# Two heads' value products in one step, a second gate and up pair by blocks, and a seventh Fourier half ahead of the norm, in a hybrid encoder layer on eight cores

## The chip, the cores and the metric

The kernel runs as one program on the 8 NeuronCores of one Trainium2 chip. Every core computes the output of its own 8 of the 64 grid columns, for both request groups, and needs nothing from the others. The time is that of the slowest core, in microseconds (us) on the device, from launch to end.

## The reference, cut to what matters

```python
h = rmsnorm(x, g_attn) * (1 + scale1) + shift1
u, q, k, v = split(h @ w_in)               # fourier u | q | k | v, 512 columns each
f_out = fourier_mix(u, w_fmix)             # Re(2-D DFT), then a 128x128 map per group
a_out = neighbourhood_attention(q, k, v)   # 8 heads of 64, p = softmax(s), out = p @ v
mix = concat([rmsnorm(f_out, g_fout), rmsnorm(a_out, g_aout)]) @ w_o
x = x + gate1 * mix
h2 = rmsnorm(x, g_ffn) * (1 + scale2) + shift2
x = x + gate2 * ((silu(h2 @ w_gate) * (h2 @ w_up)) @ w_down)     # D_FF = 2816
```

x is (512, 1024) for the prompt and (1024, 1024) for the sample. All is in float32. A core owns 128 tokens of the sample and 64 of the prompt (192 columns in what follows), and holds the keys around them (384 and 192).

## The kernel before, in words

Five instruction streams, one for each engine, are written out by hand and meet at semaphores. SyncE (SP) issues every weight load, in order; its queue stands still while it waits. A weight unit is 128 x 1024 float32. ScalarE (ACT) rounds it to a high part (`hi_w`, L487), VectorE (DVE) or GpSimd (POOL) subtracts it for a low part (`lo_w`, L737; L480), and TensorE (PE) makes each product of high and low parts with two or three matmuls. `SPLIT_AT` and `SPLIT_O` say in which step ACT and DVE take which unit. Units 16 to 23 are the output map (`UO`), from 24 on come gate and up in turn (`UG`), so that units 24 and 25 are the first pair of gate and up, 26 and 27 the second.

**Attention** runs in 12 works w (`STEPS`): for each of four pairs of heads j the sample of the first head (i = 0), of the second (i = 1), and the prompt of both (i = 2). Work w is spread over steps s of one loop on each engine: scores one step ahead on PE, the biased minimum on DVE and the exponential on ACT in step w, the division on DVE in step w + 1, the turn of p by PE (`turn_p`) and its copy to `pt` by ACT in step w + 2, the value product (`attend`) on PE and the copy of its result to `mix` on ACT in step w + 3. `pt` has two buffers: ACT's copy for work w waits until `a_summed` says that the value product of work w - 2 is over. All value products write one bank (`AV_BANK`), so `attend` also waits for the copy before it (`a_ready`, counted by `copies_a`). For i < 2 a value product is three matmuls with 64 stationary columns, in array columns 0 to 63 or 64 to 127. Each float32 matmul is two records of the trace.

Into these steps PE also puts the conditioning products (`ada_unit`, L1031), the Fourier input products (`fourier_u`, L1232, in steps 0 to 7), the Fourier maps (`fourier_map`, L1295) and from step 12 on the Fourier halves of the output map (`out_mix(o, 0)`). The last `fourier_u` frees four weight slots: SP's loads of units 21 to 24 wait for it.

**After the attention** its last squares are summed on PE (L1271), ACT takes the root (`root_mix(1)`), DVE inverts, scales the attention half (L934), and ACT and DVE split it again. While this goes on PE makes Fourier halves up to `AHEAD`. Then follow the attention halves `out_mix(o, 1)`, and per o a chain on ACT and DVE: the new x (`own`), its h2 in two parts (L683, L952), its squares (L677). The first gate and up pair follows block by block (k) as h2 comes, with the sums of squares `x1_sums(k)` between, then the other 21 pairs one after the other.

The names and lines that the change touches: `copies_a` L326, `AHEAD` L372, ACT's copies of the value products L649 to L661, `attend` L1249 to L1266, the step loop's call of it L1309, the block loop of gate and up with the loop over the other pairs behind it, from L1352 on.

## Time and profile before

| what | value |
|---|---|
| runs | 396.99, 381.82, 379.53 us; median 381.82 us |
| profiled execution | 379.13 us, span of its slowest core (7) 377.0 us |
| spans of the eight cores | 374.3 to 377.0 us |
| granted TensorE clock | 0.999 to 1.000 on all cores |
| busy, core 7 | PE 356.9 us, DVE 246.9, ACT 211.6, POOL 59.9 |

The span runs from the first to the last instruction of a core; the profiled execution's own time is 2.1 us longer. An engine that is busy to 95% has little to give back but the work itself, and its few gaps; where the gaps are, and who ends them, is in the waits and the timeline.

### The profile page before, as it was taken

The page shows a single profiled execution, that of the slowest core. Times are in us where ns is not written, and L with a number is a line of the kernel's source. Part 1 is how long each engine was busy: PE and PEld are TensorE (multiplying, and loading weights), DVE is VectorE, ACT ScalarE, POOL GpSimd, SP SyncE. Part 2 cuts the span into 40 slices and gives each one's busy share as a digit, 9 for nine tenths or more (in the row PEclk, how much of TensorE's full clock was granted, in tenths as well). Part 3 has the DMA queues.
Part 4 walks back from the last instruction along what each step waited for, and adds up shares of the span by engine and source line. Part 5 has one row for each costly group of instructions (what it writes and reads, how often), then busy time and mean ns, then how long its engine had stood idle before and what let it go on. Part 6 is the DMA issues. An engine that isn't in the chain of part 4 may idle for free.

```text
span 377.0 us, 6131 instructions; the slowest of 8 cores (374.3 to 377.0 us)
## 1 busy us (share of the span) xinstructions
PE 356.9 (95%) x2396; PEld 317.5 (84%) x2396; DVE 246.9 (66%) x466; ACT 211.6 (56%) x406; POOL 59.9 (16%) x52
## 2 busy tenths in 40 slices
PE   0899897999999999999999979999999999999996
PEld 0897577788777777677779979999999999999996
DVE  3694109526896835943466999877777778597812
ACT  4792139731812338555695678666666666476200
POOL 0000000196203900000000002432222220000000
PEclk9999999999999999999999999999999999999999
DMA  7999994893498668875751758877877777839200
GB/s 210 314 335 334 342 328 166 230 321 147 170 296 297 214 218 273 273 242 212 229 218 57 231 216 226 250 217 233 232 226 231 231 220 226 228 107 341 101 12 21
DMA packets 21052, 84.62 MB, mean 224 GB/s; under 512 B 2448, under 2 KB 4128, under 8 KB 17824
## 3 DMA queue, kind: packets, MB, share of 16 engines
q1 hardware_dynamic: 20688, 81.98, 68.3%
q0 software_dynamic: 336, 2.26, 2.1%
q8 instruction: 19, 0.31, 0.4%
q14 instruction: 9, 0.07, 0.1%
HBM read 83.44 MB, written 0.79 MB: 223 GB/s over the span
## 4 chain that ended last, share of the span: by engine, by line
PE 75%; DMA 9%; DVE 5%; ACT 4%; SPq 4%; issue 2%; DVEq 0%; ACTq 0%
PE bank L1134 29%; PE bank L1136 12%; DMA ada<-in_w_ada 7%; PE bank L1126 7%; PE bank L1193 6%; PE bank L1031 5%; PE bank L1232 4%; PE bank L1081 3%; SPq L388 2%; PE bank L1133 2%; DMA w_raw<-in_weights 2%; SPq L380 2%; DVE w_lo L737 2%; ACT m L540 1%; ACT w_hi L487 1%
## 5 line engine op out<-in xcount | busy, mean ns | idle before, releaser
L737 DVE TENSOR_TENSOR w_lo<-w_raw,w_hi 128x1024 fp32r<-128x1024 f32 x80 | 97.4, 1246 | 28.1 <-ACT w_hi L487 28.1
L1134 PE MATMUL bank<-h,w_hi 128*128 128x388 f32 (+1 forms) x384 | 111.2, 361 | 1.0 <-DVE h L952 1.0
L487 ACT ACTIVATE w_hi<-w_raw 128x1024 fp32r<-128x1024 f32 x90 | 91.1, 1049 | 12.4 <-DMA w_raw<-in_weights 12.3
L1136 PE MATMUL bank<-h,w_lo 128*128 128x194 f32 (+1 forms) x336 | 84.6, 252 | 0.0
L1134 PEld LDWEIGHTS bank<-h,w_hi 128*128 128x128 f32 x384 | 69.1, 189 | 2.1 <-DVE h L952 1.3
L1136 PEld LDWEIGHTS bank<-h,w_lo 128*128 128x128 f32 x336 | 64.1, 191 | 0.0
L480 POOL TENSOR_TENSOR w_lo<-w_raw,w_hi 128x1024 fp32r<-128x1024 f32 x10 | 26.0, 2602 | 152.8 <-ACT w_hi L487 152.8
L1134 PE MATMUL bank<-act_hl,w_hi 128*128 128x384 f32 x176 | 50.0, 358 | 0.0
L1136 PE MATMUL bank<-act_hl,w_lo 128*128 128x192 f32 x168 | 42.1, 250 | 0.0
L1134 PEld LDWEIGHTS bank<-act_hl,w_hi 128*128 128x128 f32 x176 | 32.5, 188 | 0.0
L1136 PEld LDWEIGHTS bank<-act_hl,w_lo 128*128 128x128 f32 x168 | 32.1, 191 | 0.0
L706 ACT ACTIVATE gu_tmp<-bank 128x388 f32<-128x388 f32 x22 | 10.9, 495 | 30.8 <-PE bank L1134 30.8
L1058 PE MATMUL bank<-ts_hi,x_hi 128*128 128x256 f32 x64 | 18.3, 308 | 10.0 <-DVE ts_hi L782 8.8
L1031 PE MATMUL bank<-ada,silu_pad 128*32 128x512 f32 x192 | 25.6, 604 | 1.4 <-DMA ada<-in_w_ada 1.3
L457 POOL TENSOR_SCALAR hf<-hf,coef 128x256 f32<-128x256 f32 (+1 forms) x16 | 14.3, 913 | 72.2 <-DVE hf L355 72.2
L998 DVE TENSOR_TENSOR gu<-bank,gu_tmp 128x388 f32<-128x388 f32 x22 | 12.3, 561 | 19.6 <-ACT gu_tmp L706 19.5
L1126 PE MATMUL bank<-h,w_hi 128*128 128x288 f32 x128 | 22.9, 300 | 1.4 <-DVE h L823 1.4
L1058 PEld LDWEIGHTS bank<-ts_hi,x_hi 128*128 128x128 f32 x64 | 12.7, 211 | 11.8 <-DVE ts_hi L782 8.8
L1126 PEld LDWEIGHTS bank<-h,w_hi 128*128 128x128 f32 x128 | 18.6, 189 | 4.3 <-issue 4.0
L1193 PE MATMUL bank<-w_hi,h 128*128 128x512 f32 x64 | 20.1, 395 | 0.4 <-issue 0.4
L1134 PE MATMUL bank<-mix_hl,w_hi 128*128 128x384 f32 x64 | 19.3, 367 | 0.7 <-DVE mix_hl L900 0.7
L1058 PE MATMUL bank<-ts_lo,x_hi 128*128 128x256 f32 x64 | 17.9, 301 | 0.0
(171 smaller groups left out, 639.0 us busy)
## 6 DMA issues: line engine op xcount, KB each, us to landing
w_raw<-in_weights SPq DMA_DIRECT2D x90, 512.0 KB, 5.4
ada<-in_w_ada SPq DMA_DIRECT2D x24, 1024.0 KB, 9.7
x_raw<-in_x_tok SPq DMA_DIRECT2D x12, 512.0 KB, 14.2
nb_s<-in_bias_s POOLq DMA_DIRECT2D x1, 1536.0 KB, 12.2
ts_raw<-in_tab_s SPq DMA_DIRECT2D x1, 768.0 KB, 10.1
own<-in_xt_own SPq DMA_DIRECT2D x1, 768.0 KB, 12.5
y_t<-y SPq DMA_DIRECT2D x8, 96.0 KB, 3.2
nb_p<-in_bias_p POOLq DMA_DIRECT2D x1, 384.0 KB, 15.6
```

The source lines that it names most:

```text
L457: pool.tensor_scalar(hf[:, k, :, c], hf[:, k, :, c], scalar_of(coef1, k, r), None, ALU.mult).then_inc(hf_scaled, 1)
L480: pool.tensor_tensor(w_lo[s][:], w_raw[s][:], w_hi[s][:].bitcast(F32), ALU.subtract).then_inc(w_ready["pool"], 1)
L487: act.activation(w_hi[s][:], w_raw[s][:], ACT.Copy).then_inc(w_hi_ready, 1)
L737: dve.tensor_tensor(w_lo[s][:], w_raw[s][:], w_hi[s][:].bitcast(F32), ALU.subtract).then_inc(w_ready["dve"], 1)
L998: dve.tensor_tensor(gu[:, j % 2], bank[:, b:b + 2, 0:MOVE], gu_tmp[:, j % 2], ALU.add).then_inc(gu_added, 1)
L1031: last = pe.matmul(bank[PAD * q:PAD * q + PAD, ADA_BANK[g]], silu_pad[:, k], ada[a][:, 512 * q:512 * q + 512], start=k == 0, stop=k == KT - 1)
L1058: last = pe.matmul(bank[:, k // 2, 256 * (k % 2):256 * (k % 2) + 256], x[X_BUF[t]][:, 128 * k:128 * k + 128], table[:, t], start=t == 0 an ...
L1126: last = pe.matmul(bank[:, K_BANK[j] + c, 0:KC], a[:, k], h[:, k, i, KC * c:KC * c + KC], start=k == 0 and a is hi and i == 0, stop=k == K ...
L1134: last = pe.matmul(out[:, 0:2 * n], w[0], both, start=start, stop=stop)
L1136: last = pe.matmul(out[:, 0:n], w[1], hi, start=False, stop=False)
L1193: last = pe.matmul(out, h[:, 2 * i + k, a, c], b[:, k], start=first and e == 0, stop=end and e == 2)
L1232: last = pe.matmul(bank[:, U_BANK, 0:2 * OWN], a[:, k], b[:, k].rearrange("p c n -> p (c n)"), start=k == 0 and e == 0, stop=k == KT - 1 a ...
```

## The change

It does three things.

The value products of both sample heads of a pair of heads are made in one call, in the step of the second (i = 1). The step of the first makes none. The matmuls alternate between the heads, one in array columns 0 to 63, one in 64 to 127, and write one 128 x 128 result, which ACT copies at once. `a_summed` rises by 2 then, and `copies_a` counts three copies for a pair of heads, where it counted four.

`AHEAD` rises from 6 to 7: `out_mix(6, 0)` is made before the attention halves.

The second gate and up pair (units 26 and 27) is no longer made as a whole behind the first: blocks 0 to 2 of it come behind block 5 of the first pair, 3 to 5 behind block 6, 6 and 7 behind block 7.

```diff
@@ -323,7 +323,7 @@
 
         def copies_a(w):
 
-            return 4 * (w // 3) + (1, 2, 4)[w % 3]
+            return 3 * (w // 3) + (0, 1, 3)[w % 3]
 
         def unit_ready(n):
 
@@ -369,7 +369,8 @@
         ADA_TURN = {1: 16, 2: 17, 3: 18, 4: 19, 5: 20, 7: 21, 8: 22, 10: 23}
         SPLIT_AT = {1: 15, 2: 16, 3: 17, 4: 18, 6: 19, 8: 20, 9: 21, 10: 22, 11: 23, 13: 24}
         OUT_AT = {12: 0, 13: 1, 14: 2}
-        AHEAD = 6
+        AHEAD = 7
+        SECOND_AT = {5: (0, 1, 2), 6: (3, 4, 5), 7: (6, 7)}
         A_SUM_AT = {10: (0, 1), 12: (2,)}
 
         with nc.Block() as block:
@@ -650,14 +651,14 @@
                         w = s - 3
                         j, i, n = key_parts(w)
                         part = bank[:, AV_BANK, 0:128]
-                        act.wait_ge(a_summed, w + 1)
-                        if i < 2:
-                            r = slice(64 * i, 64 * i + 64)
-                            act.activation(mix[r, FT + j, 0:OWN_S], part[r, :], ACT.Copy).then_inc(a_ready, 1)
-                        else:
+                        if i:
+                            act.wait_ge(a_summed, w + 1)
+                        if i == 1:
+                            act.activation(mix[:, FT + j, 0:OWN_S], part, ACT.Copy).then_inc(a_ready, 1)
+                        elif i == 2:
                             act.activation(mix[0:64, FT + j, OWN_S:OWN], part[0:64, 0:64], ACT.Copy).then_inc(a_ready, 1)
                             act.activation(mix[64:128, FT + j, OWN_S:OWN], part[64:128, 64:128], ACT.Copy).then_inc(a_ready, 1)
-                            act.wait_ge(a_ready, 4 * j + 4)
+                            act.wait_ge(a_ready, 3 * j + 3)
                             act.activation(sq_mix[:, FT + j], mix[:, FT + j], ACT.Square).then_inc(a_squared, 1)
                     if s in F_AT:
                         hi_fourier_mix(F_AT[s])
@@ -1249,21 +1250,23 @@
                 def attend(w):
                     j, i, n = key_parts(w)
                     pe.wait_ge(pt_ready, w + 1)
-                    if w == 0:
+                    if w == 1:
                         pe.wait_ge(v_ready, 5)
                         pe.wait_ge(q_rooted, FT)
-                    if w:
+                    else:
                         pe.wait_ge(a_ready, copies_a(w - 1))
                     out = bank[:, AV_BANK, 0:128]
-                    if i < 2:
+                    if i == 1:
                         for m in range(3):
-                            last = pe.matmul(out[64 * i:64 * i + 64, :], v[:, m, 128 * j + 64 * i:128 * j + 64 * i + 64],
-                                             pt[:, w % 2, 128 * m:128 * m + 128], start=m == 0, stop=m == 2)
+                            for e in range(2):
+                                r = slice(64 * e, 64 * e + 64)
+                                last = pe.matmul(out[r, :], v[:, m, 128 * j + 64 * e:128 * j + 64 * e + 64],
+                                                 pt[:, (w - 1 + e) % 2, 128 * m:128 * m + 128], start=m == 0, stop=m == 2)
                     else:
                         for m in range(2):
                             last = pe.matmul(out, v[:, 3 + m, 128 * j:128 * j + 128],
                                              pt[:, w % 2, 128 * m:128 * m + 128], start=m == 0, stop=m == 1)
-                    last.then_inc(a_summed, 1)
+                    last.then_inc(a_summed, 2 if i == 1 else 1)
 
                 def mix_sums(half, ready, ks):
                     for k in ks:
@@ -1304,7 +1307,7 @@
                         turn_mod(1)
                     if 0 <= s - 2 < STEPS:
                         turn_p(s - 2)
-                    if 0 <= s - 3 < STEPS:
+                    if 0 <= s - 3 < STEPS and (s - 3) % 3:
                         attend(s - 3)
                     if s in F_AT:
                         fourier_map(F_AT[s])
@@ -1356,7 +1359,11 @@
                         gate_up(0, i, (k,))
                     if k >= 3:
                         x1_sums(k)
-                for j in range(1, FF):
+                    for m in SECOND_AT.get(k, ()):
+                        pe.wait_ge(x1_ready, 2 * 7)
+                        for i in range(2):
+                            gate_up(1, i, (m,))
+                for j in range(2, FF):
                     if j < 3:
                         pe.wait_ge(x1_ready, 2 * KT)
                     elif j == 3:
```

The order of the built programs shows where this puts PE's instructions. In the names `pt` and `v` belong to the value products, `ident,p` to the turns, `ada` to a conditioning product. The lines of the changed kernel are shifted by one to three. In step 3 and step 4 of the attention PE has, before:

```order
L1246 MATMUL bank<-ident,p 128x128 [waits v_ready,p_ready]
L1246 MATMUL bank<-ident,p 128x128 x2
L1260 MATMUL bank<-pt,v 64x128 [waits q_rooted,v_ready,pt_ready]
L1260 MATMUL bank<-pt,v 64x128 x2
L1295 MATMUL bank<-ut,maps 128x192 [waits u_ready,mod_ready]
L1295 MATMUL bank<-ut,maps 128x192
L1031 MATMUL bank<-ada_130,silu_pad 32x512 [waits ada_ring_in0]
...
L1246 MATMUL bank<-ident,p 128x128 [waits pt_ready,p_ready]
L1246 MATMUL bank<-ident,p 64x128
L1260 MATMUL bank<-pt,v 64x128 [waits a_ready,pt_ready]
L1260 MATMUL bank<-pt,v 64x128 x2
L1031 MATMUL bank<-ada_131,silu_pad 32x512 [waits ada_ring_in1]
```

and now:

```order
L1247 MATMUL bank<-ident,p 128x128 [waits v_ready,p_ready]
L1247 MATMUL bank<-ident,p 128x128 x2
L1298 MATMUL bank<-ut,maps 128x192 [waits u_ready,mod_ready]
L1298 MATMUL bank<-ut,maps 128x192
L1032 MATMUL bank<-ada_130,silu_pad 32x512 [waits ada_ring_in0]
...
L1247 MATMUL bank<-ident,p 128x128 [waits pt_ready,p_ready]
L1247 MATMUL bank<-ident,p 64x128
L1263 MATMUL bank<-pt,v 64x128 [waits q_rooted,v_ready,pt_ready]
L1263 MATMUL bank<-pt,v 64x128 x5
L1032 MATMUL bank<-ada_131,silu_pad 32x512 [waits ada_ring_in1]
```

The three matmuls of step 3 have gone to step 4, where six stand instead of three, and the wait for `pt` of the first head is gone with them.

At the end of the block loop, w_hi_195 and w_hi_203 are units 24 and 25 (the first pair), w_hi_204 and w_hi_205 units 26 and 27 (the second), w_hi_196 is unit 28. Around block 6 of the first pair PE now has:

```order
L1135 MATMUL bank<-h_162,w_hi_204 128x388 [waits w_ready,x1_ready]
L1137 MATMUL bank<-h_162,w_lo_192 128x194
L1135 MATMUL bank<-h_162,w_hi_205 128x388 [waits w_ready]
L1137 MATMUL bank<-h_162,w_lo_193 128x194
L1135 MATMUL bank<-h_162,w_hi_195 128x388 [waits w_ready,h2_ready]
L1137 MATMUL bank<-h_162,w_lo_183 128x194
L1135 MATMUL bank<-h_162,w_hi_203 128x388 [waits w_ready]
L1137 MATMUL bank<-h_162,w_lo_191 128x194
L1332 MATMUL bank<-sqx,ones_all 128x192 [waits x1_squared]
L1135 MATMUL bank<-h_162,w_hi_204 128x388 [waits w_ready,x1_ready]
L1137 MATMUL bank<-h_162,w_lo_192 128x194
L1135 MATMUL bank<-h_162,w_hi_205 128x388 [waits w_ready]
```

Before, the row with sqx was followed by block 7 of the first pair, and units 26 and 27 came as a whole behind it.

Ahead of the attention halves PE has, before:

```order
L1134 MATMUL bank<-mix_hl,w_hi_200 128x384 [waits fourier_ready]
L1136 MATMUL bank<-mix_hl,w_lo_188 128x192
L1134 MATMUL bank<-mix_hl,w_hi_196 128x384 [waits attention_ready,w_ready,mix_rooted]
L1136 MATMUL bank<-mix_hl,w_lo_184 128x192
L1134 MATMUL bank<-mix_hl,w_hi_196 128x384 [waits attention_ready]
```

and now:

```order
L1135 MATMUL bank<-mix_hl,w_hi_200 128x384 [waits fourier_ready]
L1137 MATMUL bank<-mix_hl,w_lo_188 128x192
L1135 MATMUL bank<-mix_hl,w_hi_201 128x384 [waits fourier_ready,w_ready]
L1137 MATMUL bank<-mix_hl,w_lo_189 128x192
L1135 MATMUL bank<-mix_hl,w_hi_201 128x384 [waits fourier_ready]
L1137 MATMUL bank<-mix_hl,w_lo_189 128x192
L1135 MATMUL bank<-mix_hl,w_hi_196 128x384 [waits attention_ready,w_ready,mix_rooted]
```

The Fourier half of w_hi_201 (unit 22, o = 6) now stands ahead of the first attention half (w_hi_196, unit 16).

## Rows read from the trace of the kernel before

**Rows 1.** The page's first part, core 7: busy time, share of the span and records of each engine.

```profile
PE 356.9 (95%) x2396; PEld 317.5 (84%) x2396; DVE 246.9 (66%) x466; ACT 211.6 (56%) x406; POOL 59.9 (16%) x52
```

**Rows 2.** Windows, core 7: stretch and length in us, busy us (records), PEclk, DMA, GB/s.

```profile
148.30:182.00 33.70, 33.70 (x203) 24.76 (x204) 19.74 (x54) 18.01 (x48) 0.00 (x0) 1.00 0.67 227
182.00:205.20 23.20, 22.15 (x151) 17.80 (x149) 15.01 (x34) 18.73 (x48) 0.00 (x0) 1.00 0.60 197
205.20:222.10 16.90, 16.90 (x116) 16.85 (x116) 14.39 (x47) 10.97 (x34) 0.00 (x0) 1.00 0.74 238
222.10:226.30 4.20, 2.31 (x15) 1.77 (x13) 3.89 (x11) 3.40 (x6) 0.00 (x0) 1.00 0.13 51
226.30:373.80 147.50, 147.46 (x1026) 147.20 (x1024) 108.36 (x191) 87.04 (x150) 26.02 (x10) 1.00 0.66 198
```

**Rows 3.** Timeline of PE in attention step 3: start, us until its last end, what.

```profile
157.35 0.87 PE L1260 MATMUL bank<-pt,v 128*64 128x128 f32 x6
158.15 0.92 PE L1295 MATMUL bank<-ut,maps 128*128 128x192 f32 x4
```

**Rows 4.** Chain that ended last: start, us on the chain, what and records.

```profile
72.77 1.72 PE bank L1160 x4
74.48 1.00 PE bank L1031 x8
...
167.96 0.45 PE bank L1264 x4
...
181.88 6.09 DMA w_raw<-in_weights
```

**Rows 5.** Line 1260 alone: ns minimum/median/maximum of one record, first and last start.

```profile
L1260 PE MATMUL bank<-pt,v x48: 272/273/323, 157.4 to 197.5; 128*64 128x128 f32 x48
```

**Rows 6.** Timeline of ACT, attention steps 9 to 14 (idle before, and its releaser, in brackets).

```profile
187.99 1.06 ACT L487 ACTIVATE w_hi<-w_raw 128x1024 fp32r<-128x1024 f32 x1 [0.23 <-DMA w_raw<-in_weights]
...
195.29 0.26 ACT L656 ACTIVATE mix<-bank 64x128 f32<-64x128 f32 x1
195.57 1.28 ACT L612 ACT_TABLE_LOAD   x1
...
197.18 0.54 ACT L647 ACTIVATE pt<-bank 64x128 f32<-64x128 f32 x2
...
198.03 0.27 ACT L656 ACTIVATE mix<-bank 64x128 f32<-64x128 f32 x1
198.33 1.06 ACT L487 ACTIVATE w_hi<-w_raw 128x1024 fp32r<-128x1024 f32 x1
199.59 0.22 ACT L658 ACTIVATE mix<-bank 64x64 f32<-64x64 f32 x1 [0.19 <-PE bank L1264]
...
200.08 0.36 ACT L661 ACTIVATE sq_mix<-mix 128x192 f32<-128x192 f32 x1
```

**Rows 7.** Timeline of PE from attention step 13 to the first attention half.

```profile
196.58 0.39 PE L1246 MATMUL bank<-ident,p 128*128 128x128 f32 x2
196.90 0.87 PE L1260 MATMUL bank<-pt,v 128*64 128x128 f32 x6
...
200.79 0.47 PE L1134 MATMUL bank<-mix_hl,w_hi 128*128 128x384 f32 x1
...
204.26 0.25 PE L1136 MATMUL bank<-mix_hl,w_lo 128*128 128x192 f32 x1
205.18 0.42 PE L1134 MATMUL bank<-mix_hl,w_hi 128*128 128x384 f32 x1 [0.68 <-DVE mix_hl L900]
```

**Rows 8.** Timeline of DVE: the low part of unit 27.

```profile
221.08 1.22 DVE L737 TENSOR_TENSOR w_lo<-w_raw,w_hi 128x1024 fp32r<-128x1024 f32 x1 [0.17 <-ACT w_hi L487]
```

**Rows 9.** Timeline of PE, blocks 6 and 7 of the first gate and up pair, then the second.

```profile
223.35 0.44 PE L1134 MATMUL bank<-h,w_hi 128*128 128x388 f32 x1 [1.00 <-DVE h L952]
...
225.41 0.36 PE L1133 MATMUL bank<-h,w_lo 128*128 128x194 f32 x1 [0.88 <-DVE h L952]
...
226.29 0.47 PE L1134 MATMUL bank<-h,w_hi 128*128 128x388 f32 x1
```

## The prediction, made before the changed kernel ran

> **What bounds it now.** I read the page's busy times first: PE works in 356.9 us of 377.0 [rows 1]. So the next question is where its 20 us of gaps lie and where it is full, and the windows by stage tell that [rows 2]. From 148.3 to 182.0 and from 205.2 to 222.1 PE has no gap. From 182.0 to 205.2 it lacks 1.05 us, from 222.1 to 226.3 1.89 us. From 226.3 to 373.8, the rest of gate and up and the down product, it lacks 0.04 of 147.5 us. Whatever lets PE begin that last stretch earlier therefore moves the end, as long as weights keep ahead. The granted clock is 1.00 in each of these rows. The chain of waits and the timelines then show what PE waits for at three places:
>
> - Behind the last `fourier_u` the chain leaves PE for a weight load of 6.09 us [rows 4]: its slot was freed at 181.88, and ACT waits 0.23 us for it at 187.99 [rows 6]. From there ACT works through attention steps 9 to 13 without a gap that matters.
> - Before the first attention half PE waits 0.68 us for the normed tiles [rows 7].
> - Before blocks 6 and 7 of the first gate and up pair it waits 1.00 and 0.88 us for h2, which comes from DVE [rows 9].
>
> **Part 1, value products side by side.** Before, a call has three matmuls, six records, and takes 158.15 - 157.35 = 0.80 us [rows 3]. The full-width call has four records in 0.45 us, 0.112 each [rows 4]; so 0.80 is 6 x 0.112 and 0.13 to get in and out. Two calls take 1.60. If the two column halves run at once, the new call lasts as long as one old one, 0.80; if one after the other, 0.13 + 12 x 0.112 = 1.47. The row nearest to this is the conditioning product: eight records of 512 columns, in strips of 32 array columns, take 1.00 us, where four records of 512 columns over the full width take 1.72, 0.43 each [rows 4]. Eight in series would be 3.44; strips do run at once. I take 0.80, and keep 1.47 as the upper end; below 0.80 nothing, since six records of one half stay in series.
>
> The calls of steps 3, 6, 9 and 12 go, those of 4, 7, 10 and 13 become pairs. Two of the removed calls lie before 181.88, where PE is full: the slots of units 21 to 24 come free 2 x 0.80 = **1.60 us** earlier, and with them the load for which ACT waits at 187.99. The conditioning transfer that still lands in that time is issued behind a PE product of step 7, and moves by the same 1.60. The third removed call (step 9) gains nothing, as ACT waits for the load.
>
> The new wait: ACT's `pt` copy of the work behind a pair needs the buffer that the pair reads, one step later than before. In steps 4 and 7 ACT idles anyway (18.0 us busy of 33.7 [rows 2]) and in step 10 PE has the pair done before ACT comes. In step 13 it counts. ACT: its mix copy at 195.29 is gone (0.28 to the next start), so all behind it could start 1.88 earlier, the `pt` copy of 197.18 at 195.30 [rows 6]. PE: the turns of 196.58 come at 194.98, as the step before still hangs on ACT. The pair follows after 0.32, from 195.30 to 196.10 [rows 7], and ACT's `pt` copy starts at 196.17, 0.87 later than it could. It ends after 0.85 at 197.02. The copy of the pair, one for two heads' rows, is not longer than the old one by the row of 198.03 (0.30 to the next start): 197.32. Behind it is queued unit 24's high part, until 198.3. The last value product (PE free at 197.3) is ready by 198.0, so ACT's last copies and squares, which took from 199.59 to 200.44 [rows 6], end at 199.15. Their sum on PE and the half behind it, which begins at 200.79 before [rows 7], come about **1.3 us** earlier, the half at 199.5. The root, the inversion and the split behind it are untouched, so the first normed tile is there 1.3 us earlier, at 203.9.
>
> **Part 2, a seventh half ahead.** Three halves take from 200.79 to 204.35 [rows 7], 1.19 each. Four, from 199.49 on, last until 204.25. The first attention half therefore starts at 204.25 and not at 203.9: of 1.3 us **0.9** are left. The 1.19 us come back later, as the half no longer stands between attention halves. But there ACT and DVE set the pace: h2 for block 5 and on comes from their chain, so this buys PE only a longer wait, which part 3 fills. ACT's and DVE's chain from the first attention half on moves by 0.9 as a whole.
>
> **Part 3, the second pair by blocks.** A product is two records, 2 x 147.5 / 1026 = 0.29 us [rows 2]. The pair is 16 products, 4.6 us, and ends before at 226.29 + 4.6 = 230.9 [rows 9]. Now six products come behind block 5. They wait for x1 of o = 6, which DVE makes before the low part of unit 27, and for this low part, ready at 221.08 + 1.22 = 222.30 [rows 8], now 221.4. PE stands in front of it, with the first product done; queued behind are blocks 6 and 7, whose h2 stands in DVE's queue behind the same low part, so nobody is held up by the wait. From 221.4 on 5 products of the second pair, 2 of block 6, 6, 2 of block 7 and 4 remain: 19 x 0.29 = 5.5 us. The sums of squares between them and the restarts behind them cost 0.4 each: of the 2.31 us busy in 222.1 to 226.3, four products are 1.15, three sums the rest [rows 2]. Two sums: 0.8. h2 of block 6 (PE starts on it at 223.35 before, 222.45 now) and of block 7 (225.41, now 224.5) are there when PE comes, at 222.9 and 225.5. So the pair ends at 221.4 + 6.3 = 227.7 instead of 230.9: **3.2 us** earlier, 0.9 from the parts before and 2.3 from this one. The root of the second norm needs the last sum, now near 226.3, as before; nothing waits for it on PE until the fourth pair. Unit 28 is next and its low part follows unit 27's at once on DVE, over two us before 227.7.
>
> Sum: 3.2 us. The profiled execution took 379.13 us, 2.7 below the median of the runs shown (381.82), in which one run of 396.99 counts. The mean of 379.13, 379.53 and 381.82 is 380.2, and I forecast 380.2 - 3.2 = **377.0 us**.
>
> **Rivals.**
>
> - *The halves run one after the other* (1.47 a pair). For: a weight load of 64 columns stands before every record, and the two halves share their rows. Against: the conditioning row. Then 181.88 moves by 2 x 0.13 only, the pair of step 13 ends at 198.1, ACT's last squares at 201.2, 0.75 later than before; with four halves behind the sum the first attention half starts 1.1 late. 1.1 - 2.3 = -1.2: **379.0**. The Trainium skill's page TensorE: Matmul & The Clock Gate (Part 3: Packing small matmuls — row/col tiling) states that a weight load overlaps running matmuls only where its row group differs; by that rule, which the conditioning row contradicts, this rival would hold.
> - *Each change of half drains the array: slower.* A record alone lasts 273 ns [rows 5]; if each of the 12 had to end before the next, a pair takes 3.3 us. Place: steps 4 and 7 delay the loads by 2 x 1.7 = 3.4, and the pair of step 13 ends at 203.6; ACT's last squares come at 206.7, 6.2 late, the first attention half 6.5 late. 6.5 - 2.3 = +4.2: **384.4**. It decides from a pair of 2.2 us on. Against: the old calls, with the same tile throughout, keep 0.112, and the conditioning product changes strips without a price. The Trainium skill's page TensorEngine Tiling (Array Packing), Key Properties, says that a change of mode drains, not one of the tile alone.
> - *The loads don't come earlier.* DMA is at 0.60 of the window's time on the mean [rows 2], but in a burst behind 181.9. If unit 21 lands at 187.97 as before, the attention gains nothing, step 13's new wait costs 0.3 and the seventh half another 0.3: 0.6 - 2.3 = -1.7, **378.5**.
> - *The second pair fills nothing,* as unit 27 or x1 comes later than I hold: only 0.9 is left, **379.3**.
> - *All four pairs pay*, ACT's wait notwithstanding: 3.2 + 2.3 = 5.5, **374.7**.
>
> **Numbers.** Chances: forecast 0.55, halves in series 0.14, loads 0.12, no filling 0.07, drain 0.06, all four 0.06. Executions of the same kernel lie 1.4 us to either side of their mean, so the forecast alone reaches from 375.6 to 378.4. The range, 374.3 to 381.0, takes in all cases but the drain, with some of this scatter. 2%, about what a measurement of this kernel can tell from no change, is 7.6 us, more than any case moves; faster by that much 0.08, slower 0.05, within 0.87, where the ends are left to cases that I don't see.
>
> **What would show it.** Right: six records of one half and six of the other in about 0.8 us at each pair; the last `fourier_u` near 180.3 and ACT's wait for unit 21 ended near 186.4; a short wait of ACT in step 13 for the pair; the first attention half near 204.3 with no wait before it; one wait of PE, of about a us, in block 5 for unit 27's low part, and none for h2 behind it; unit 28's first product near 227.7. Wrong: pairs of 1.5 us or more, a load that still lands at 188, h2 waits that stay, or a new gap of PE after 230, where weights would be late.

## The result, and the profile after

The changed kernel takes 374.8 us where the kernel before, run beside it, takes 381.2: the ratio is 0.9856, 95% interval [0.9825, 0.9887]. Run once more later beside 17 other executions of the kernel before it took 375.97 against 380.26: 0.9892 [0.9863, 0.9922]. So 4.1 to 5.5 us are gone, where 3.2 were forecast; the forecast time, 377.0 us, lies 1.0 to 2.2 us above the two results. One of the four executions of the changed kernel took 421.83 us with four cores at a mean granted clock of 0.82 to 0.88; such slow executions enter the medians, but not the ratios nor the counts over executions below. The profiled execution took 374.77 us, the span of its slowest core (2) is 372.6 us, those of all eight 368.3 to 372.6 us.

The page's busy times (as [rows 1]), then the windows of core 2, cut at nearly the same places of the program as [rows 2]:

```profile
PE 351.9 (94%) x2396; PEld 313.8 (84%) x2396; DVE 263.1 (71%) x466; ACT 210.5 (56%) x402; POOL 59.3 (16%) x52
```

```profile
146.50:180.20 33.70, 33.45 (x215) 25.00 (x214) 21.81 (x58) 18.85 (x48) 0.00 (x0) 1.00 0.73 251
180.20:203.40 23.20, 21.64 (x160) 17.78 (x159) 15.24 (x36) 18.13 (x46) 0.00 (x0) 1.00 0.61 197
203.40:218.00 14.60, 14.60 (x103) 14.60 (x102) 12.02 (x41) 8.43 (x28) 0.00 (x0) 1.00 0.72 234
218.00:226.60 8.60, 7.98 (x53) 7.46 (x53) 7.66 (x18) 7.69 (x16) 0.88 (x1) 1.00 0.23 93
226.60:369.50 142.90, 142.82 (x994) 142.57 (x993) 121.67 (x189) 85.88 (x146) 25.45 (x10) 1.00 0.63 204
```

PE is busy 5.0 us less with the same 2396 records. The first window begins earlier in the program than that of [rows 2]; the 0.25 us that it lacks are a wait for `p_stat` (0.24 us at 148.67), which the kernel before has too, just ahead of its window. Before the first attention half PE now lacks 1.56 us of work, more than before (1.05); in the stretch of the first gate and up pair it lacks 0.62 instead of 1.89. The last stretch is as full as it was, and begins with the second pair done.

Cores and executions start their attention at different times (first score product at 140 to 145 us, in every kernel), so stages are best compared by intervals between starts of PE records on the same core. The table gives them from one profiled execution of each kernel, as the median of the eight cores; within a kernel the cores agree to 0.1 us, except where others stand in brackets.

| stage, us | before | after | forecast | measured |
|---|---|---|---|---|
| first scores to last `fourier_u` | 38.39 | 36.41 | -1.6 | -1.98 |
| to the last turn of p | 14.98 (14.81 to 15.76) | 14.25 (13.42 to 15.35) | 0 | -0.73 |
| to the last sum of attention squares | 4.07 | 4.23 (5.23 on core 5) | +0.3 | +0.16 |
| to the first attention half | 4.42 | 4.73 | +0.4 | +0.31 |
| to unit 28's first product | 25.83 | 23.34 | -2.3 | -2.49 |
| to the end | 145.93 | 145.93 | 0 | 0.00 |
| sum | | | -3.2 | -4.73 |

The second row scatters most. Other kernels below whose code is the same up to the last turn have medians of 14.38, 14.46 and 15.06 there where it is the code after, and of 14.85, 14.92 and 15.01 where it is the code before. So the -0.73 of this one pair of profiles is about -0.4 on the mean of four each.

Now the places of the prediction. The timeline of PE on core 2 (start, us until its last end, what), steps 3 and 4:

```profile
157.62 0.82 PE L1298 MATMUL bank<-ut,maps 128*128 128x192 f32 x4
158.37 1.06 PE L1032 MATMUL bank<-ada,silu_pad 128*32 128x512 f32 x8
...
162.19 0.88 PE L1263 MATMUL bank<-pt,v 128*64 128x128 f32 x12
162.99 1.07 PE L1032 MATMUL bank<-ada,silu_pad 128*32 128x512 f32 x8
```

Twelve records of two heads take 162.99 - 162.19 = 0.80 us, what six of one head took [rows 3]. The line by itself (ns minimum/median/maximum of one record, first and last start) shows the records as long as those of [rows 5]; only that two run at a time is new:

```profile
L1263 PEld LDWEIGHTS bank<-pt,v x48: 133/137/137, 162.2 to 195.1; 128*64 128x64 f32 x48
L1263 PE MATMUL bank<-pt,v x48: 272/273/324, 162.2 to 195.2; 128*64 128x128 f32 x48
```

The chain that ended last on core 2, behind the last `fourier_u` (compare [rows 4]), and ACT's timeline there and in step 13 (compare [rows 6]):

```profile
180.25 5.85 DMA w_raw<-in_weights
```

```profile
184.49 0.42 ACT L624 ACTIVATE mix_hl<-bank,vec 128x192 fp32r<-128x192 f32 x1
...
186.12 1.06 ACT L488 ACTIVATE w_hi<-w_raw 128x1024 fp32r<-128x1024 f32 x1 [0.99 <-DMA w_raw<-in_weights]
187.09 0.60 ACT L638 ACTIVATE p<-p,p_stat 128x384 f32<-128x384 f32 x1
...
195.59 0.55 ACT L648 ACTIVATE pt<-bank 64x128 f32<-64x128 f32 x2 [0.73 <-PE bank L1263]
```

The slot comes free at 180.25 and the load lands at 186.10; forecast were 180.28 and 186.4. That they agree so closely is luck: this core began its attention 0.39 us later than core 7 of the kernel before (143.49 against 143.10). Counted from the first scores the slot comes free 2.0 us earlier (36.76 against 38.78), where 1.6 were forecast. And ACT waits 0.99 us for the load, not 0.23, with the exponential of step 10 behind it. PE feels it in steps 11 and 12, where before it waited 0.2 us in all for ACT on core 7 (PE's waits by line on core 2 from 180 to 230 us; us in total, times, longest):

```profile
PE bank L1267 <- ACT mix L657: 0.8, 1, 0.8
PE bank L1040 <- ACT mrow L521: 0.7, 1, 0.7
PE bank L1135 <- DVE w_lo L738: 0.4, 1, 0.4
PE bank L1135 <- DVE h L953: 0.2, 1, 0.2
```

The 0.68 us for the normed tiles [rows 7] are gone from this list, and so are the two waits for h2 ahead of blocks 6 and 7 [rows 9]. DVE's and PE's timelines show what stands in their place:

```profile
219.19 1.22 DVE L738 TENSOR_TENSOR w_lo<-w_raw,w_hi 128x1024 fp32r<-128x1024 f32 x1 [0.16 <-ACT w_hi L488]
```

```profile
218.62 0.44 PE L1135 MATMUL bank<-h,w_hi 128*128 128x388 f32 x1 [0.21 <-DVE h L953]
...
219.81 0.25 PE L1137 MATMUL bank<-h,w_lo 128*128 128x194 f32 x1
220.47 0.45 PE L1135 MATMUL bank<-h,w_hi 128*128 128x388 f32 x1 [0.41 <-DVE w_lo L738]
...
222.79 0.47 PE L1135 MATMUL bank<-h,w_hi 128*128 128x388 f32 x1
...
224.63 0.28 PE L1134 MATMUL bank<-h,w_lo 128*128 128x194 f32 x1
...
226.51 0.54 PE L1135 MATMUL bank<-h,w_hi 128*128 128x388 f32 x2
```

PE waits 0.41 us for unit 27's low part (L738, 219.19 + 1.22 = 220.41) and then works through: block 6 at 222.79, block 7 at 224.63, unit 28 with the second record of the last row, at 226.71. From the low part to unit 28 that is 6.3 us, as worked out.

### The profile page after: what moved, and what is told of

Its sections match the earlier page's. It is cut to its first block, busy times and chain, and to the rows that moved or that the text cites. A ratio compares the mean times of both kernels' runs of the same rounds, so it can differ in the third digit from the quotient of the medians.

```text
span 372.6 us, 6130 instructions; the slowest of 8 cores (368.3 to 372.6 us)
## 1 busy us (share of the span) xinstructions
PE 351.9 (94%) x2396; PEld 313.8 (84%) x2396; DVE 263.1 (71%) x466; ACT 210.5 (56%) x402; POOL 59.3 (16%) x52
## 4 chain that ended last, share of the span: by engine, by line
PE 65%; DMA 15%; SPq 6%; ACT 6%; DVE 5%; issue 2%; DVEq 0%; ACTq 0%
PE bank L1135 31%; PE bank L1137 13%; DMA ada<-in_w_ada 8%; DMA w_raw<-in_weights 7%; PE bank L1194 6%; PE bank L1233 4%; PE bank L1032 3%; SPq L389 3%; SPq L381 2%; PE bank L1134 2%; DVE w_lo L738 2%; ACT m L541 1%; ACT w_hi L488 1%; PE bank L1219 1%; DVE rk L844 1%
## 5 line engine op out<-in xcount | busy, mean ns | idle before, releaser
L738 DVE TENSOR_TENSOR w_lo<-w_raw,w_hi 128x1024 fp32r<-128x1024 f32 x80 | 97.8, 1251 | 27.6 <-ACT w_hi L488 27.6
L488 ACT ACTIVATE w_hi<-w_raw 128x1024 fp32r<-128x1024 f32 x90 | 91.2, 1050 | 12.8 <-DMA w_raw<-in_weights 12.8
L990 DVE SCALAR_TENSOR_TENSOR a<-gu,sg 128x128 f32<-128x128 f32 (+1 forms) x44 | 24.7, 602 | 0.2 <-ACT sg L713 0.2
L1006 DVE TENSOR_TENSOR gu<-gu,r 128x384 f32<-128x384 f32 x22 | 17.7, 804 | 0.8
```

The source lines that it names most:

```text
L488: act.activation(w_hi[s][:], w_raw[s][:], ACT.Copy).then_inc(w_hi_ready, 1)
L738: dve.tensor_tensor(w_lo[s][:], w_raw[s][:], w_hi[s][:].bitcast(F32), ALU.subtract).then_inc(w_ready["dve"], 1)
L990: dve.scalar_tensor_tensor(a32[:, j % 2, c], gu[:, j % 2, 1, c], gu[:, j % 2, 1, OWN + r:OWN + r + 1], sg[:, j % 2, c], ALU.add, ALU.mult) ...
L1006: dve.tensor_tensor(products, products, r2[:].unsqueeze(1).broadcast_to([128, 2, OWN]), ALU.mult).then_inc(gu_scaled, 1)
```

## Experiments

The theory: each of the three parts does in its own stage what the sum says, and the stages add up; what is over the forecast comes out of the attention, where removed value products pull work ahead of ACT's wait for unit 21. The first rival was that the surplus is one of executions, of the starts or of the granted clock, and not of work. In all ratios below, the kernel before ran beside the kernel on the same chip.

**The value products alone.** From the changed kernel, with parts 2 and 3 taken back:

```diff
-        AHEAD = 7
-        SECOND_AT = {5: (0, 1, 2), 6: (3, 4, 5), 7: (6, 7)}
+        AHEAD = 6
...
-                for j in range(2, FF):
+                for j in range(1, FF):
```

> Part 1 alone: the value products of two heads side by side, with six Fourier halves ahead and the second gate and up pair as a whole, as before. Theory A (the halves run at once, and each removed call frees 1.0 us, 0.8 of its own and 0.2 of getting in and out): from the first scores to the last fourier_u 36.4 us instead of 38.4; the first attention half 2 to 2.8 us earlier; the waits for h2 before blocks 6 and 7 stay at 1.0 and 0.9 us; time 2 to 3 us below the kernel before. Rival B (the halves run one after the other): 38.1 from the first scores to the last fourier_u, time within 0.5 us of before. Rival C (the attention's gain is lost at the load of unit 21): 36.4, but the first attention half where it was, time as before.

378.54 us, 0.9945 [0.9925, 0.9965]. The stages: 36.42 (37.61 on core 7), 14.46 (13.7 to 15.1), 4.24, 4.42, 25.84 (27.31 on core 2, with a stretch at the lower clock). The first attention half comes 2.3 us earlier, so rivals B and C fall; the waits for h2 stay at 1.00 and 0.89 us. Part 1 is worth 1.97 + 0.52 - 0.17 = 2.3 us by the stages and 2.1 by the ratio.

**The blocks alone.** The kernel before with `SECOND_AT`, its loop behind each block, and the other pairs from the third on.

```diff
+        SECOND_AT = {5: (0, 1, 2), 6: (3, 4, 5), 7: (6, 7)}
...
+                    for m in SECOND_AT.get(k, ()):
+                        pe.wait_ge(x1_ready, 2 * 7)
+                        for i in range(2):
+                            gate_up(1, i, (m,))
-                for j in range(1, FF):
+                for j in range(2, FF):
```

> Part 3 alone: the second gate and up pair by blocks, value products and six halves ahead as before. Theory A: the two waits for h2 (1.0 and 0.9 us) vanish, the low part of unit 27 is nearly ready when PE comes (a wait under 0.3 us), and unit 28's first product comes 23.6 us behind the first attention half instead of 25.85; time 2.2 us below the kernel before. Rival (nothing is filled, or the weights of the pair come late): 25 us or more, time within 1 us of before.

376.56 us, 0.9899 [0.9882, 0.9917]: 3.85 us less. The stage to unit 28 takes 23.43 instead of 25.83, that is 2.40 less, all others are as before. PE's waits by line on core 2 from 180 to 231 us are down to one, that for the normed tiles:

```profile
PE bank L1135 <- DVE mix_hl L901: 0.7, 1, 0.7
```

So the filling alone explains 2.4 of 3.85; 1.4 us are left that no stage shows. Where they come from is seen in the granted clock, two experiments on.

**The seventh half alone.** The kernel before with one number changed.

```diff
-        AHEAD = 6
+        AHEAD = 7
```

> Part 2 alone: seven Fourier halves ahead of the norm, all else as before. Theory A: the 0.68 us wait before the first attention half is replaced by 1.2 us of work, so this half starts 0.4 to 0.5 us later, and the longer gap before h2 takes up what PE saves later; time 0.3 to 0.5 us above the kernel before. Rival (PE saves the half in the output map and keeps it): time 0.7 us below.

381.66 us, 1.0029 [1.0006, 1.0052]: this part by itself costs 1.1 us. The stage to the first attention half takes 4.73 instead of 4.42. The wait for h2 ahead of block 6 grows from 1.00 to 1.67 us, and nothing fills it. And the stage to unit 28 takes 25.77 us on three cores, but 27.3 to 28.3 on the five whose mean granted clock is 0.991 to 0.995. Windows of core 0 and then of core 1 (stretch and length, busy us of PE, PEld, DVE, ACT, POOL with their records, then the granted clock, the DMA share, GB/s):

```profile
219.00:222.00 3.00, 1.33 (x9) 1.04 (x8) 3.00 (x8) 2.20 (x7) 0.00 (x0) 1.00 0.04 15
222.00:223.70 1.70, 0.83 (x6) 0.53 (x5) 1.39 (x4) 1.70 (x5) 0.00 (x0) 1.00 0.00 0
223.70:227.20 3.50, 3.50 (x14) 3.50 (x13) 3.28 (x4) 3.50 (x6) 1.72 (x1) 0.51 0.68 246
```

```profile
222.00:223.70 1.70, 0.88 (x6) 0.58 (x4) 1.53 (x4) 1.70 (x6) 0.00 (x0) 1.00 0.44 178
223.70:227.20 3.50, 1.78 (x10) 1.48 (x11) 3.18 (x10) 2.71 (x6) 0.00 (x0) 1.00 0.00 0
227.20:230.00 2.80, 2.80 (x21) 2.80 (x20) 2.57 (x4) 2.80 (x5) 1.19 (x1) 1.00 0.63 222
```

On core 0 PE works at 0.51, the lower of its two levels (1.2 GHz), behind the two waits for h2. Its timeline there:

```profile
221.22 0.45 PE L1134 MATMUL bank<-h,w_hi 128*128 128x388 f32 x1 [1.67 <-DVE h L952]
...
223.28 0.36 PE L1133 MATMUL bank<-h,w_lo 128*128 128x194 f32 x1 [0.87 <-DVE h L952]
...
224.52 0.78 PE L1134 MATMUL bank<-h,w_hi 128*128 128x388 f32 x1
```

Core 1 has the same waits (1.67 and 0.88 us, some 3 us later) and stays at 1.00. A record of high parts takes 0.58 to 0.78 us on the one and 0.36 to 0.47 on the other, and the stage 27.36 against 25.78: a stretch at the lower level costs its core 1.6 us. The Trainium skill, TensorE: Matmul & The Clock Gate, section HAM oscillation — how this bites in real kernels, tells of a kernel whose PE falls to the lower clock in its waits for data, again and again. The trace agrees on core 0, where the clock fell behind waits of 1.67 and 0.87 us; on core 1 the same waits left it at 1.00.

**Work in place of the waits.** Was it the waits that brought the lower clock? The kernel before, with four products whose result nobody reads ahead of blocks 6 and 7:

```diff
+                    if k in (5, 6):
+                        for _ in range(4):
+                            pe.matmul(bank[:, 7, 0:2 * MOVE], w_hi[0][:, 5], h2[:, 5], start=True, stop=True)
```

> The kernel before, with four matmuls whose result nobody reads behind block 5 and behind block 6 of the first gate and up pair (0.2 us each, into a bank that is free there), so that PE is kept busy in the two gaps before blocks 6 and 7, and nothing else comes earlier. Theory D (in most executions of the kernel before, the granted clock of some cores falls behind these gaps, and the slowest core is then one of them; filling the gaps removes that): from the first attention half to unit 28 25.8 us on every core, no core's mean clock at 0.995, and the time 0.8 to 1.3 us below the kernel before though no useful work moved. Rival (the falls come from elsewhere, or cost nothing): clocks of 0.995 on some cores as before, time as before or 0.2 us above.

379.45 us, 0.9981 [0.9952, 1.001]. PE is busier by 8 records (2404), its waits for h2 fall to 0.29 and 0.19 us on core 2, and from the first attention half to the end it takes 171.75 us (before 25.83 + 145.93 = 171.76). So the run saves no work. Its time is 0.7 us lower, which the interval does not tell from nothing, so the theory's 0.8 to 1.3 us are not shown. What the run does show is the clock. Over its 12 executions 0.33 of 8 cores on the mean have a mean granted clock of 0.996 or less; with the kernel before it is 2.4 (58 executions, 2.25 to 2.44 on each of three chips), with the seventh half alone 6.0 (10), with the blocks alone 0.2 (5), with the value products alone 2.5 (11), with the changed kernel 1.0 (9). Where the waits for h2 are there the count is high, where they are longer it is highest, where they are filled it is low.

The mean clock does not say where the stretch lies; only profiled executions do. With the seventh half alone all five begin between 222.2 and 225.6 us, at the waits for h2, and with the value products alone the one begins at 220.2. With the kernel of the last experiment below, which has these waits too, the two begin at 19.7 and 45.0 us. So not every fall counted here is one of these waits, though filling them removes most.

In the kernel before a core with such a mean clock takes 377.4 us on the mean against 375.6 of the others, and in three quarters of the executions (44 of 58) the slowest core is one of them; its profiled execution had none. The cores without such a mean clock take 375.6 us before, 373.1 with the blocks alone and 371.0 with the changed kernel. That is 2.6 and 4.6 us less, near the 2.4 and 4.7 of the stages. So most of the 1.4 us that no stage of the blocks alone shows lies with the slowest of eight cores; what the filled waits bring there by themselves is this run's 0.7, which is not clear of nothing.

**The pair head by head.** The changed kernel with the two loops of `attend` exchanged, all of the first head before the second.

```diff
-                        for m in range(3):
-                            for e in range(2):
+                        for e in range(2):
+                            for m in range(3):
```

> The changed kernel, but in each pair all six records of the first head stand before the six of the second, so that no two neighbours write different array columns (but one). Theory A (the halves run at once because they alternate): a pair takes 1.45 us instead of 0.80; the last fourier_u comes 37.7 us behind the first scores instead of 36.4, the first attention half 1.3 to 2 us later than in the changed kernel, time 1.3 to 2 us above it. Rival (the engine finds the overlap whatever the order, or there is none): pair and time as in the changed kernel.

376.52 us, 0.9912 [0.9882, 0.9943]. A pair takes 161.81 - 160.73 = 1.08 us, on core 1's timeline of PE:

```profile
160.73 1.15 PE L1263 MATMUL bank<-pt,v 128*64 128x128 f32 x12
161.81 1.06 PE L1032 MATMUL bank<-ada,silu_pad 128*32 128x512 f32 x8
```

That is neither the rival's 0.80 nor the theory's 1.45. In the records the second head's first starts 6 ns behind the first head's third, at 161.008 and 161.002, and the two then run beside each other: without the order in the code PE finds part of the overlap by itself. The first stage takes 36.97, 0.56 more: two pairs by 0.28. The time is not to be told from that of the changed kernel.

**Without the seventh half, and with later splits.** Two more from the changed kernel. The first takes back part 2 (`AHEAD = 6`). The second takes the high parts of units 21, 22 and 23 one step later on ACT, and with them the low parts on DVE, so that ACT's exponential of step 10 no longer stands behind the load:

```diff
-        SPLIT_AT = {1: 15, 2: 16, 3: 17, 4: 18, 6: 19, 8: 20, 9: 21, 10: 22, 11: 23, 13: 24}
+        SPLIT_AT = {1: 15, 2: 16, 3: 17, 4: 18, 6: 19, 8: 20, 10: 21, 11: 22, 12: 23, 13: 24}
```

> The changed kernel with six Fourier halves ahead instead of seven: parts 1 and 3 without part 2. Theory A (the seventh half delays the norm's followers by 0.3 us and gives back at most what the wait for unit 27 costs): first attention half 0.3 us earlier, 23.4 us from there to unit 28, time 0 to 0.4 us below the changed kernel. Rival (the seventh half is what makes room for the blocks): 24.5 us from there to unit 28, time 0.8 us above it.

375.4 us, 0.9864 [0.9829, 0.9899]: not to be told from the changed kernel. The stages give 0.31 less to the first attention half and 0.06 more behind it, so the rival's 24.5 us fall; the attention's end scatters by 2.4 us over the cores (13.7 to 16.1) and hides this.

> The changed kernel with the high and low parts of units 21, 22 and 23 taken one attention step later (steps 10 to 12 instead of 9 to 11), so that ACT no longer stands at unit 21's load ahead of the exponential of the next work. Theory A (the end of the attention hangs on that load's landing, which differs between cores): from the last fourier_u to the last turn 13.0 to 13.5 us on all cores instead of 13.4 to 15.4, time 0.5 to 1 us below the changed kernel. Rival (ACT's own work sets the end, the landing does not): 14.2 us in the middle, time as the changed kernel.

373.0 us, 0.9804 [0.9766, 0.9843]. The attention's end takes 12.76 us, now on all cores alike, 1.5 less than the median of the changed kernel and less than the 13.0 to 13.5 expected.

**Both together**: `AHEAD = 6` and the later splits, first beside the kernel before alone, then beside the changed kernel on the same chip.

> The two edits before together: six halves ahead, and the parts of units 21 to 23 a step later. Theory A: both add up, 0.5 to 1.4 us below the changed kernel. Rival: no more than the better of the two.

372.6 us, 0.9797 [0.9757, 0.9836]: not to be told from the later splits alone, so theory and rival stay open.

> The changed kernel once more, beside the next two on one chip. Theory (the time saved is 4.8 us of work and waits, and some 0.6 us of stretches at the lower clock that no longer follow the waits for h2): 0.983 to 0.989 of the kernel before, first scores to last fourier_u 36.4 us, end of the attention another 13.4 to 15.4 us by core, at most 1 of 8 cores with a mean granted clock below 0.9965 where the kernel before has 2 to 3. Rival (the first result was a good draw of the start of the cores): 0.990 or above.

375.97 us, 0.9892 [0.9863, 0.9922], as told above: just outside the 0.983 to 0.989 expected, with the rival's 0.990 in the interval too. On the mean 1.0 of 8 cores have the lower mean clock, as expected. The first stage takes 36.40, the attention's end 13.8 to 15.7 by core, and up to unit 28 the five stages together are 0.1 us longer than in the first profile. So the 4.6 to 4.7 us of the stages are not those of one execution.

> The changed kernel with six Fourier halves ahead and the splits of units 21, 22 and 23 one step later, on the same chip as the changed kernel itself. Theory: last fourier_u to last turn 12.8 us and squares' sum to first attention half 4.4 us, so 1.5 to 2.5 us below the changed kernel's median. Rival (the difference between the two came from two chips or two calls): within 0.5 us of the changed kernel.

372.84 us, 0.9802 [0.9774, 0.983]: 3.1 us below the changed kernel's median, more than the 1.5 to 2.5 expected. By the stages it is 12.76 against 14.38, 4.33 against 4.23, 4.42 against 4.73 and 23.41 against 23.34, 1.8 us on the median core. The rest goes with the clock: no core of its four executions has a mean clock of 0.996 or less, against 1.0 of 8 in the changed kernel, and the cores without one take 369.3 against 371.2 us, 1.9 less. Over the three runs with the later splits beside pairs and blocks it is 2 cores in 13 executions, over the four runs with pairs and blocks and without these splits 21 in 23. ACT's timeline on core 2 shows the point: the exponential (L638) of step 10 comes ahead of unit 21's high part (L488), and no row has a wait for the load.

```profile
183.64 0.62 ACT L638 ACTIVATE p<-p,p_stat 128x384 f32<-128x384 f32 x1
...
185.20 1.06 ACT L488 ACTIVATE w_hi<-w_raw 128x1024 fp32r<-128x1024 f32 x1
```

This version is faster than the kernel before and than the changed kernel, whose interval lies above its own.

**The later splits in the kernel before**, with the same line of the table and nothing else. Did the load hold the attention already there?

> The kernel before with the weight splits of units 21, 22 and 23 one step later, and nothing else. Theory (already before the change the end of the attention hangs on ScalarE standing at the load of unit 21): last fourier_u to last turn falls from 15.0 to 12.8 to 13 us on all cores, the total 1.5 to 2.2 us below the kernel before, about 0.995. Rival (before the change ScalarE waited only 0.2 us for that load, [0.23 <-DMA], so the later split moves nothing that the turns wait for): 14.8 to 15.0 us and within 0.5 us of the kernel before.

380.02 us, 0.9985 [0.996, 1.001]. The attention's end takes 14.44 us on every core, 0.54 less than the median of before, and 0.2 of it is lost again in the next stage (4.28 instead of 4.07). The theory's 12.8 to 13 fell; the rival's 14.8 to 15.0 missed by a little too, but its total held. The four kernels together read:

| last `fourier_u` to last turn, us | splits as they were | one step later |
|---|---|---|
| value products one by one | 14.98 | 14.44 |
| in pairs | 14.25 | 12.76 |

With the later splits the pairs are worth 1.68 us in this stretch, as they were they are worth 0.73. The other 0.95 are lost to ACT's wait for unit 21 and to the order of its high part and the exponential. The cores of the two first profiles tell the wait by itself. Without one the stretch takes 14.81 us before (cores 0, 2, 4 and 6, to 0.02) and 13.42 in the changed kernel (core 7), 1.39 less; and it grows nearly one for one with the wait, to 14.52 with 0.99 (core 2) and 14.98 with 1.45 (core 0).

## Why the prediction held where it did, and where it missed

*What a pair lasts*: held, 0.80, and rival 1 with its 1.47 fell. Rival 2, a drain at each change of half, would have shown in the same row, with 3.3 us. The 64-column loads of both heads use all 128 rows, last 137 ns each, and twelve of them lie within 0.80 us together with twelve matmuls of 273 ns. The Trainium skill (TensorE: Matmul & The Clock Gate, Part 3: Packing small matmuls — row/col tiling) would have a weight load overlap running matmuls only where the row group differs; the measurement decides against that rule here.

*What a removed call is worth*: mis-sized. The forecast had 0.80 for each, 1.60 up to the last `fourier_u`; measured were 1.98, 1.0 for each. Step 3 shows what else goes. Before, the Fourier map behind the value product takes 0.85 us to the next product (158.15 [rows 3] to 159.00), and 158.37 - 157.62 = 0.75 without it; behind a full-width value product of the kernel before it takes 0.75 too (168.24 to 168.99). The turns ahead take 0.42 us to the value product's first record before (156.93 to 157.35), and 0.33 to the map now (157.29 to 157.62). The sum took the call's own time and left its neighbours out.

*Unit 21's load*: it moved with the last `fourier_u`, as forecast, only further. The step that failed is that the third removed call (step 9) gains nothing because ACT waits for the load. That rests on core 7's wait of 0.23 us; of the other cores of the same profile three waited 0.2 to 0.8 us and four not at all. And the removed call shortens ACT's own way to the load. From unit 20's high part to unit 21's ACT was ready after 3.69 us before (184.07 to 187.76) and after 2.69 now (182.44 to 185.13, core 2). A mix copy of 0.27 us is gone, and so is a wait for the Fourier map behind the removed call:

```profile
187.12 0.42 ACT L623 ACTIVATE mix_hl<-bank,vec 128x192 fp32r<-128x192 f32 x1 [0.58 <-PE bank L1295]
```

The row of 184.49 above has no such wait. So, counted from the first scores, the load landed 2.3 us earlier, but ACT came 3.0 us earlier, and it waited 0.25 to 1.45 us on seven cores. The third pair's gain was put at nothing; 0.73 came through in these profiles (0.4 on the mean of four) where 1.68 come with the later splits.

*Step 13's new wait of ACT for the pair*: held, 0.73 to 0.75 us on seven cores where 0.87 was worked out, 1.94 on core 5, whose clock was at 0.50 at that time (below). *The seventh half*: held, 0.31 for 0.3 to 0.4, and no wait before the first attention half. *The blocks*: held, 2.49 for 2.3, though the wait for unit 27 is 0.41 us and not about 1: PE comes to it later than was worked out, and the end of the stretch hangs on the low part, not on PE's arrival.

*What the sum lacked*: the seventh half's price behind itself. The forecast had PE wait longer for h2 and asked nothing for it. Alone it costs 1.1 us, of which the stages of the cores without a stretch at the lower clock show 0.25; the rest comes with the lower clock on the cores that wait. In the changed kernel the blocks fill that wait, so this does not appear. The granted clock was 1.00 in all rows that the forecast read, and it had no term for it: the profiled execution of the kernel before did not show what most of its executions have.

The three parts alone give -2.1, -3.85 and +1.1, together -4.85 us; the changed kernel has -4.1 and -5.5 in its two runs, and -4.6 on the cores without the lower mean clock. Of the 4.7 us in the stages 1.5 are more than forecast: 0.4 in the removed calls, 0.7 at the attention's end, 0.1 to 0.2 in each of the three stages behind. The rival *All four pairs pay* named 374.7 us, next to the 374.8 measured, but by chance: it had the first attention half 3.2 us earlier, and the stages give 2.2.

## What to carry to other kernels

When work is taken out ahead of a transfer, ask who else becomes faster up to the point that waits for it: here the transfer landed 2.3 us earlier, but the engine that uses it came 3.0 us earlier, and part of the gain stood behind one early split until that was moved by a step. Read a wait on all cores before a term is put at nothing because of it. Count of a removed call also what it does to its neighbours, from the start of the instruction before it to the start of the one behind. And where PE has waits of a us in a row, fill them with work that is due later anyway: the work counts, and fewer cores fell to the lower clock where that was done (0.2 to 0.33 of 8 instead of 2.4).

## What the runs showed of the hardware

Two products of 64 columns in different halves of the array run side by side though they use the same rows: 12 records in 0.80 us where 6 took 0.80, and 1.08 if all of one half stands ahead of the other.

Behind waits the granted clock can fall to its lower level on some cores of an execution and not on others that have the same waits. In the profiled execution of the changed kernel there are two such places. On core 6 it is near the start, from 18.8 us on, behind a wait of PE of 2.35 us for `x_lo`. On core 5 it is in the attention's end, behind waits of 0.91 us for ACT's mix copy and 1.09 us for `mrow`. Windows of core 5, and PE's row of the pair in it, which takes 1.48 us instead of 0.80:

```profile
191.40:192.40 1.00, 1.00 (x8) 1.00 (x8) 1.00 (x2) 0.98 (x2) 0.00 (x0) 0.99 0.52 213
192.40:195.80 3.40, 3.40 (x21) 2.69 (x20) 1.85 (x7) 1.43 (x5) 0.00 (x0) 0.50 0.02 6
195.80:198.00 2.20, 2.20 (x18) 2.20 (x18) 0.79 (x1) 2.04 (x6) 0.00 (x0) 1.00 0.00 0
```

```profile
193.57 1.55 PE L1263 MATMUL bank<-pt,v 128*64 128x128 f32 x12
195.05 0.69 PE L1135 MATMUL bank<-mix_hl,w_hi 128*128 128x384 f32 x1
```

A profile with a mean clock of 0.999 to 1.000 on every core, as that of the kernel before, does not show that its typical execution is free of this.
